# A ninth slot in the gather's ring for a kept weight chunk, in a two-layer decoder trunk

**Profile.** How to read it: one execution, slowest core, us unless ns; L and a number is a source line. 1 busy time by engine, 2 the same in 40 slices (tenths; PEclk the granted TensorE clock), 3 DMA queues, 4 the chain that set the end, 5 groups by cost and what they waited for, 6 DMA issues and landing times.

```text
span 2991.6 us, 31408 instructions
## 1 busy us (share of the span) xinstructions
PE 2631.0 (88%) x8784; PEld 1375.1 (46%) x8784; DVE 2215.9 (74%) x5940; ACT 1253.8 (42%) x3799; POOL 1294.9 (43%) x1069
## 2 busy tenths in 40 slices
PE   7689998899988998788898889989898899988787
PEld 6445453554544534444354544455443554532232
DVE  6488967878778876678767886788867878666664
ACT  3145444353444544344344443435434354443333
POOL 0134355334453344334344345533345333456565
PEclk9799999999999999999999999999999999999999
DMA  5499999999999999999999999999999999999998
GB/s 212 162 421 408 407 418 417 414 401 402 421 417 419 402 407 416 420 383 403 414 414 418 418 413 401 415 420 402 413 413 421 417 384 378 422 421 421 421 395 369
DMA packets 167696, 1192.27 MB, mean 399 GB/s; under 512 B 20312, under 2 KB 20320, under 8 KB 24672
## 3 DMA queue, kind: packets, MB, share of 16 engines
q0 software_dynamic: 147456, 1073.81, 87.4%
q1 hardware_dynamic: 20064, 116.45, 9.6%
HBM read 1188.09 MB, written 2.10 MB: 398 GB/s over the span
## 4 chain that ended last, share of the span: by engine, by line
PE 38%; DMA 24%; DVE 18%; issue 9%; POOL 8%; ACT 3%; POOLq 0%; DVEq 0%; ACTq 0%; SPq 0%
PE acc L1079 25%; DMA ring<-uv,eidx 24%; POOL ring L586 8%; PE ps L849 6%; DVE ring L1578 6%; PE ps L841 2%; PE ps L1033 2%; DVE mix L1406 1%; ACT diag L804 1%; DVE routing L1487 1%; DVE routing L1480 1%; ACT acts L798 1%; PE ps L931 1%; DVE routing L1494 1%; PE ps L1066 1%
## 5 line engine op out<-in xcount | busy, mean ns | idle before, releaser
L1079 PE MATMUL acc<-ring,diag 128*128 128x512 f32 x4096 | 1936.4, 621 | 285.4 <-ACT diag L804 284.2
L586 POOL DMA_INDIRECT ring<-uv,eidx x1024 | 1287.5, 1257 | 1674.3 <-PE acc L1079 1247.6
L1578 DVE CUSTOM_DVE_ANT_0 ring<-xn,ring 128x1024 f32<-128x1024 f32 x1024 | 1223.5, 1224 | 601.5 <-DMA ring<-uv,eidx 589.0
L1079 PEld LDWEIGHTS acc<-ring,diag 128*128 128x128 f32 x4096 | 776.2, 197 | 1349.1 <-issue 813.1
L796 ACT ACTIVATE gel<-dots 128x1 f32<-128x1 f32 x1024 | 206.4, 202 | 1167.4 <-DVE dots L1578 1164.8
L804 ACT ACTIVATE diag<-ident,acts 128x128 f32<-128x128 f32 x1024 | 411.0, 401 | 63.8 <-PE acc L1079 31.0
L798 ACT ACTIVATE acts<-gel,gates 128x1 f32<-128x1 f32 x1024 | 301.7, 295 | 33.4
L841 PE MATMUL ps<-wr,xT 128*128 128x256 f32 (+3 forms) x864 | 153.2, 330 | 3.0 <-DMA wr<-w_all 3.0
L1406 DVE SCALAR_TENSOR_TENSOR mix<-glu,pcol,mix 128x128 f32<-128x128 f32 x480 | 147.6, 349 | 7.4
L841 PEld LDWEIGHTS ps<-wr,xT 128*128 128x128 f32 x864 | 137.8, 192 | 32.8 <-issue 18.2
L849 PEld LDWEIGHTS ps<-xT,kept 128*128 128x128 f32 x1088 | 127.1, 194 | 10.2 <-issue 7.2
(11 more groups left out here) (277 smaller groups left out, 1580.9 us busy)
## 6 DMA issues: line engine op xcount, KB each, us to landing
wr<-w_all SPq DMA_DIRECT2D x60, 1024.0 KB, 9.3
kept<-w_all SPq DMA_DIRECT2D x22, 1024.0 KB, 10.4
ring<-uv,eidx POOLq DMA_INDIRECT x1024, 12.4
wr<-w_all SPq DMA_DIRECT2D x8, 1056.0 KB, 9.7
wr<-w_all SPq DMA_DIRECT2D x12, 512.0 KB, 8.1
wr<-w_all SPq DMA_DIRECT2D x6, 640.0 KB, 8.7
pmat<-mats SPq DMA_DIRECT2D x2, 1408.0 KB
kept<-w_all SPq DMA_DIRECT2D x4, 512.0 KB, 21.5
```

The costliest lines, as they stand in the source:

```text
L586: nc.gpsimd.indirect_dma_start(out=ring[:, s * 2 * D:(s + 1) * 2 * D], out_offset=None, in_=uv[:, :], in_offset=bass.IndirectOffsetOnAxis( ...
L1079: last = T.matmul(acc[:, n * 512:(n + 1) * 512], diag[:, d * P:(d + 1) * P], ring[:, a:a + 512], start=False, stop=False, skip_group_check ...
L1578: V_.tensor_tensor_reduce(out=u_row, in0=xn(u)[:, :], in1=u_row, scale=1.0, scalar=0.0, op0=ALU.mult, op1=ALU.add, accum_out=dots[:, s:s + ...
```

**Starting point.**

| | before |
|---|---|
| median of three runs | 2997.34 us (2996.23 to 3001.75) |
| the profiled execution's own time | 2993.3 us |
| its span | 2991.6 us |
| granted TensorE clock, mean | 0.961 |
| TensorE matmul busy | 2631.0 us, 88% |
| VectorE busy | 2215.9 us, 74% |
| ScalarE busy | 1253.8 us, 42% |
| GpSimd busy | 1294.9 us, 43% |
| moved by DMA | 1192.27 MB, mean 399 GB/s |
| software queue (the gathers) | 1073.81 MB |
| hardware queue (weights, input, output) | 116.45 MB |

**Computes.**

```python
for l in range(DEPTH):                                   # 2
    proj = rmsnorm(x) @ w_in[l]
    x = x + concat(mixer_a, mixer_b, mixer_c, mixer_d)(proj) @ w_out[l]
    h = rmsnorm(x)
    q = (h @ w_pq[l]).reshape(t, 8, 2, 64)               # 8 heads, 2 halves
    sc = einsum('thpd,hpnd->thpn', q, sub_keys[l])       # 128 keys a half
    # top 16 of each half, top 16 of the 256 sums -> experts, gates (t, 8 * 16)
    a = einsum('tkd,td->tk', u_emb[l][experts], h)       # gather of u rows
    act = gelu(a) * gates
    x = x + einsum('tk,tkd->td', act, v_emb[l][experts]) # gather of v rows
```

**Patch.** The ring has 9 slots, and 4 weight chunks are kept for a layer where 5 were. The fifth, the last chunk of the output projection, is streamed through the two places of `wr` in every unit. A kept place and a ring slot have the same size, 8 KB on each partition. Since 9 does not divide the 128 gathers of a unit, the slot of a gather is its number in the whole program modulo 9, and VectorE waits for that slot's semaphore at 16 times the number of gathers that slot has had. The four groups of 4 that make up a lap of 16 stay as they were.

```diff
-KEPT = 5
+KEPT = 4
 STREAMED = NW - KEPT
...
-RING = 8
-LAPS = SLOTS // (2 * RING)
+RING = 9
+LAP = 16
...
-PER_LAP = 2 * RING // GROUP
+PER_LAP = LAP // GROUP
...
             # GpSimd: issue of the gathers (ScalarE and TensorE in the same way)
-                    s, n = i % RING, j * 2 * RING + i
+                    n = j * LAP + i
+                    s = (u * SLOTS + n) % RING
...
-                    pool.wait_ge(row_used, nth(u, SLOTS, j * 2 * RING + i + 1))
+                    pool.wait_ge(row_used, nth(u, SLOTS, j * LAP + i + 1))
...
             # VectorE: the dot product
-                    s = i % RING
+                    n = u * SLOTS + j * LAP + i
+                    s = n % RING
                     u_row = ring[:, s * 2 * D:s * 2 * D + D]
-                    dve.wait_ge(row_in[s], nth(u, 16 * SLOTS // RING, j * 32 + (i // RING + 1) * 16))
+                    dve.wait_ge(row_in[s], 16 * (n // RING + 1))
```

More of the change, by code:

```diff
@@ L1073, in turn @@
                 for i in range(q * GROUP, (q + 1) * GROUP):
-                    s = i % RING
-                    pe.wait_ge(diag_ready, nth(u, SLOTS, j * 2 * RING + i + 1))
+                    s = (u * SLOTS + j * LAP + i) % RING
+                    pe.wait_ge(diag_ready, nth(u, SLOTS, j * LAP + i + 1))
                     for n in range(2):
```

**Predicted.** The prediction took the DMA engines, busy at about 421 GB/s, to bound the kernel where the change acts. From 2997 us it took off 22 us for the ninth slot and added 15 us for six loads: 2990 us, range 2972 to 3010 us.

**Effect.** Change in run time: -0.46%.

| | before | after |
|---|---|---|
| median of seven runs each, same chip | 3001.75 us | 2987.28 us (2984.68 to 2988.39) |
| ratio | | 0.9954, 95% interval 0.9943 to 0.9964 |
| span of the profiled execution | 2991.6 us | 2985.3 us |
| granted TensorE clock, mean | 0.961 | 0.959 |
| moved by DMA | 1192.27 MB | 1198.56 MB |

The change gains about 14 us by the ratio, 0.46%.

A forecast was written before the change was run, and what follows sets the result against it.

The forecast's parts named there:

- DMA bound: Where the change acts, DMA engines are busy at about 421 GB/s, so bytes cost time: six added loads take 15 us.
- No stall of TensorE for weights: Added output-projection loads at groups 18 to 20 of 32 land in 9.3 us, over 20 us before use, without stalling TensorE.
- One gather for each long dry stretch: In dips like 1320 to 1370 us, one more gather runs ahead, 2.5 us each; over seven units 17 to 30, taken 22 us.
- A slot helps only once: While TensorE itself is the limit, an added slot gives one gather's head start, 2.5 us, kept at the stretch's end.
- The net gain: Whole kernel: 22 us won by the slot less 15 us for the added loads, from 2997 to 2990 us.
- The way to a slower kernel: Dips are pure TensorE time; just 5 us return against 15 us of traffic: 3007 us; chance of slower by over 0.2% 0.30.

**Why the prediction was right in its range, and wrong in one step.**

The main cause of the measured outcome: the kernel was limited by what the DMA engines move, and the ninth slot keeps enough gathers under way through pauses of 6 to 10 us in which TensorE frees no slot. That is worth 17 to 28 us (17 us for the slot alone between two kernels without the added loads, 28 us between two kernels with them; 18 and 19 us by their spans), against 14 us for loading a weight chunk six more times in a kernel with 8 slots. What is left, 12 to 14 us in two measurements, is the gain.

The evidence on the pauses is from the traces of the two kernels that differ in the slot alone. With 5 or more gathers under way the engines moved 420 to 421 GB/s, with 3 or 4 they moved 410 to 411. With 8 slots 3 or 4 were under way for 1173 us, with 9 for 692 us, and the volume missing then fell from 31.9 to 16.8 us, which is 15.1 us of the 16 us by which the whole fell. After pauses of 6 to 10 us in the issue of gathers, 29.2 us of volume were missing with 8 slots and 5.0 us with 9; after pauses of 10 us and more it rose from 37.0 to 45.7 us. The kernel before and the changed one show the same, 37.2 to 3.3 us and 30.5 to 43.5 us.

**DMA bound: right.** The forecast said that bytes cost time where the change acts, as the engines are busy at 421 GB/s. With the six loads added and nothing else the kernel took 3013.25 us against 3000.66 us, 14 us by the ratio, where 6.29 MB at 421 GB/s make 15 us. No stall of TensorE for weights appeared: its matmuls waited 2.6 us for them in the changed kernel, 3.0 us before.

**One gather for each long dry stretch: wrong, and that its 22 us are near what the slot is worth, 17 to 28 us, is luck.** The forecast looked at a stretch from 1320 to 1370 us in which the engines were 0.81 to 0.87 busy, took it as one event in which TensorE is the limit, and credited 2.5 us for it and for its like in seven units. The long events are not where the gain came from: the sum over all windows of 10 us with a DMA share under 0.97 hardly changed, 38.7 to 37.7 us, and what was missing after pauses of 10 us and more rose. The gain came from shorter pauses, which mostly lie in windows that count as busy: windows with a share of 0.97 and more fell short of 421 GB/s by 28.9 us before and by 8.1 us after. The forecast did not count these at all, as it measured room by the busy share. (How the fall splits depends on the line drawn; with the line at 1.00 the busy windows have 9.1 of the 21.7 us.) The stretch itself was a poor sample. From 1300 to 1390 us the kernel before was 10.0 us short of 421 GB/s and the changed one 0.9 us, but two kernels with 8 slots and 4 kept chunks were only 4.3 and 2.6 us short there: it lies in the first unit of a layer, where keeping 4 chunks changes when weights are loaded. Between 1304 and 1376 us the kernel before issues no weight load, and the kernels with 4 kept chunks issue three, some 7.5 us of volume. So most of that dip was not the slot's to fill.

A busy share of 1.00 stood beside 380 GB/s in the window from 2030 to 2040 us of the kernel before, and beside 421 in the changed one at 1.01. By the Trainium skill, Perfetto Trace Analysis, section Identifying the Most-Contended Engine, the use of the DMA side is to be judged by HBM utilization and not by occupancy, which 16 engines make misleading; the trace agrees, with these two windows. The page DMA: Bandwidth & Descriptors of the Trainium skill, section Where 436 GB/s comes from, gives 435 GB/s as the ceiling of the ports into SBUF, and about 358 GB/s as a core's half of an HBM stack, which it says binds a load from HBM; the measured 421 GB/s, on one core at work, is above the second and 3% under the first, and the measurement decides here.

**A slot helps only once: it fails as a rule per slot, too.** If each slot were worth one gather per stretch, slots would be worth the same. They aren't: from 7 to 8 slots the span shrank by 96.8 us, from 8 to 9 by 18 to 19 us, and a tenth gained nothing (its span is 7.4 us longer than with 9, its ratio 4 us with intervals that overlap; kernels compared with the same added loads). The part short in windows with a DMA share of 0.97 and more fell each time, 60.3, 24.8 and 8.1 us with the loads, 23.7, 13.6 and 6.6 us without. At 10 slots GpSimd no longer lacked a slot at some places but the row numbers of the next heads, 66.7 us in five waits where it had been 10.3 us in one with 9.

**The net gain: half of the measured one.** The forecast was 22 us won less 15 us lost, 7 us; 12 to 14 us were measured. The forecast time of 2990 us is only 3 us from the measured 2987.28 us because the kernel before took 3001.75 us in the comparison and 2997.34 us in the measurement that the forecast started from. Which of the two terms was off is open: the slot without the added loads gave 17 to 20 us, which with the 14 us for the loads leaves 3 to 6 us.

**The way to a slower kernel,** that the dry stretches are pure TensorE time and give back just 5 us, did come true for the windows with a share under 0.97 as a sum, 1.0 us. It did not decide, since the gain lay elsewhere.

What stays open is whether the added loads are cheaper beside 9 slots than the 14 us that they cost beside 8: the spans say 11 us and the ratios 4 to 7 us, with intervals that overlap. Single executions of the kernel before differ by over 16 us, and each trace is of one execution.

**What to carry to other kernels.**

Where a ring of transfers feeds a kernel that is bound by DMA, price a slot by the moved volume that falls short of the best sustained rate, added up over the whole trace, and price what it displaces by its bytes at that rate; here the first had 68 us of room, of which the slot won 16 to 18 us, and the second cost 14 us. Don't scale up one dip, and don't take the busy share for the rate. Sort the missing volume by the length of the pause in the issue of transfers before it: one more slot covers a class of pauses only a little longer than those covered already, 6 to 10 us for the ninth slot here, and leaves the longer ones. The value of slots falls fast: once those pauses are covered, the next slot meets another wait, and two traces with one slot less and one more show where.

**What the runs showed of the hardware that was not expected.**

- The DMA share doesn't tell a full queue from a nearly drained one: 1.00 at 380 GB/s and 1.01 at 421 GB/s, in windows of 10 us.
- About 5 gathers of 1 MB under way are needed for the full rate: with 8 slots the engines moved 364 GB/s with at most 2 of them under way, 410 with 3 or 4, and 421 with 5 and more.
- The time from issue to landing of a 1 MB gather grew with the slots and not with the volume moved: 10.7, 12.4, 14.9 and 17.3 us at 7, 8, 9 and 10 slots. Between kernels with the same loads the last two steps are 2.3 to 2.6 us (12.4 to 14.7 to 17.3 us without the added loads, 12.5 to 14.9 us with them), about one gather of 1.05 MB at 421 GB/s: past 8 slots, a further slot only lengthens the queue on the median.
- The highest sustained volume was 421 to 422 GB/s per slice in all kernels from 8 to 10 slots, also in the last unit, where gathers are alone.
- With 7 slots in place of 8, with the same loads, the mean granted TensorE clock fell from 0.960 to 0.944 and TensorE's matmul time rose from 2631.0 to 2679.9 us for the same work: here a shortage of data went with slower matmuls too.
